# A Conformer trunk on eight cores: rows of the last stages get one output tile per half of the PE array, and the weight queue holds at most three transfers

## The chip, the cores and the metric

The kernel runs on all 8 NeuronCores of one Trainium2 chip; two dies hold four cores each. Every core runs the same program on its own 64 of the 512 tokens, and no core waits for another. The metric is the device time in microseconds (us) of the slowest core; the tables below call it the time. The profile is that of one execution, taken on its slowest core (core 6).

## The reference

A trunk of two layers over 512 tokens plus 16 meta tokens, width 1024, all in float32. Cut to what matters:

```python
for i in range(DEPTH):                                   # DEPTH = 2, D_FF = 2816
    h_res = h_res + 0.5 * swiglu(rms_norm(h_res, ffn1_norm[i]), ffn1_w_in[i], ffn1_w_out[i])
    h = rms_norm(h_res, mix_norm[i])
    proj = h @ w_in[i]                                   # conv GLU in | q | k | v | gates
    y_a = conv_module(proj[..., :o_conv], ...)           # GLU, depthwise conv 31, LayerNorm, silu, projection
    y_b = window_sink_attention(q, k, v, sinks) @ attn_w_out[i]
    h_res = h_res + (gate_a * y_a + gate_b * y_b) @ w_out[i]
    h_res = h_res + 0.5 * swiglu(rms_norm(h_res, ffn2_norm[i]), ffn2_w_in[i], ffn2_w_out[i])
return h_res[:, N_META:]
# swiglu(h, w_in, w_out) = (silu(h @ w_in[:, :D_FF]) * (h @ w_in[:, D_FF:])) @ w_out
```

## The kernel before

**Data and stages.** Activations lie transposed: channels on the 128 partitions, tokens in the free dimension, 8 tiles (KD) of channels. Each core carries 208 columns in the first stages (its own 64 tokens, 128 before them, 16 meta tokens), 144 in the middle, and only its own 64 in the second layer's branches and in the last feed-forward. The work is a list of 215 units (UNITS, number u), each with one block of weights, mostly 1 MB, some 704 KB: feed-forward 0, mixer 0, feed-forwards 1 and 2, mixer 1, feed-forward 3 (LAST: 22 units "in", then 11 units "last"). A mixer's units are glu, k, q, v, gate, then att, conv, merge, four each.

**Order.** Every engine walks through the same list of units, in the order written by hand, and waits on semaphores: `used` (PE is done with unit u's weights), `taken` (DVE has read its sums), `w_in` (weights landed). SyncE (SP) issues the weight transfers in order of units; unit u's transfer waits until the unit that had its buffer before is used. There are 10 buffers at first and 18 from the middle on (MORE_AFTER), so unit u waits for unit u-18 in the last stages.

**Two ways to multiply.** Mostly the weights are stationary in the PE array and tokens stream. In units of mixer 1 with 64 tokens (NARROW, `products`) each 128-wide weight tile is loaded as two halves of 64 columns, each streaming 64 columns of tokens. Units listed in BY_TOKEN (att, three of conv and three of merge of mixer 1, and all of LAST) turn it round: a tile of 128 channels by 64 tokens is stationary and the weights stream, 256 or 512 columns at a time. There `by_token` puts even tiles k into one half of the array's columns (HALVES) and odd k into the other, both for the same outputs, so the two halves hold partial sums:

```python
r = HALVES[k % 2]
return mm(dst[r, :], operand, wt, start=begin, stop=last, ...)
```

After the unit ACT copies the 128x256 sums to `ev` (`token_sums`), and PE adds the halves and turns the result back, by two products with `fold`, a pair of stacked identities (`fold_sums`, called one unit later by `fold_unit`; line L910). For LAST, DVE then scales by the inverse root (`take`, L1354), ACT takes the silu (L663), POOL multiplies (`gated`, L551) into `hs`. Units "last" stream 512 columns into the PSUM tiles `ptr` and `pov`. At the end four copies, four folds, four additions to the residual (L1414) and four output transfers (L487) follow.

In the trace a float32 product shows as two MATMUL rows with a weight load each, a transpose as one.

Of the kernel before, what the change touches and what calls it, by code (L numbers as in the profile page):

```python
# [35 lines left out]
P = 128  # L36
# [50 lines left out]
SLOTS, SPLIT_SLOTS, AHEAD = 10, 3, 2  # L87
LAST = 2 * DEPTH - 1
# [28 lines left out]
def list_units():  # L117
# [19 lines left out]
    for l in range(DEPTH):  # L137
        feed_forward(2 * l)
        for kind, i in MIXER:
# [8 lines left out]
BY_TOKEN = [u for u, w in enumerate(UNITS) if (w.kind, w.at) in (("in", LAST), ("att", DEPTH - 1))  # L148
            or ((w.kind, w.at) in (("conv", DEPTH - 1), ("merge", DEPTH - 1)) and w.i < KD // 2 - 1)]
# [35 lines left out]
for _u, _w in enumerate(UNITS):  # L185
    GROUP_OF[_u] = _n
    _n += not (_w.kind == "last" or _w.kind == "out" and _w.part == 0)
# [46 lines left out]
def build(nc, x, norm_gains, params, qk_gain, sinks, key_mask, token_mask, full, halves_w, out):  # L234
    ctx = ExitStack()
    with ctx:
# [25 lines left out]
        kmask, fold = sb("kmask", [P, 2, KEYS]), sb("fold", [P, CHUNK])  # L262
# [51 lines left out]
        ev = sb("ev", [P, 4, 2 * P], at=sums)  # L314
# [25 lines left out]
        ev_done, folded, low_done, gu_done = sem("ev_done"), sem("folded"), sem("low_done"), sem("gu_done")  # L340
# [102 lines left out]

        def inner_tile(s, t):

            return (hs if s == LAST else hp)[:, t, :]

# [7 lines left out]
        @block.sync  # L455
        def _(sp):
            sp.dma_start(norm_rows[:, :, :], norm_gains).then_inc(norms_in, 16)
            first = full[UNITS[0].source, :, :, :]
            for n, b in enumerate(FIRST_PARTS):
                if n < 2:  # L460
                    k = slice(n * KD // 2, (n + 1) * KD // 2)
                    sp.dma_start(resid[:, k, :], x[:, k, :]).then_inc(x_in[n], 16)
                sp.dma_start(weights(0)[:, b, :], first[:, b, :]).then_inc(first_in[n], 16)
            for u, w in enumerate(UNITS):
                before = UNIT_BEFORE[u]
                if u == 0:
                    continue
                if u == AHEAD:
                    sp.dma_start(qk[:, :], qk_gain).then_inc(small_in, 16)
                    sp.dma_start(sink[:, :], sinks).then_inc(small_in, 16)  # L470
                    sp.dma_start(kmask[0:1], key_mask).then_inc(small_in, 16)
                    sp.dma_start(kmask[HD:HD + 1], key_mask).then_inc(small_in, 16)
                    sp.dma_start(tmask[:, :], token_mask).then_inc(small_in, 16)
                    sp.dma_start(prm[:, :, :], params).then_inc(par_in, 16)
                if u in MORE_FROM:
                    sp.wait_ge(used, MORE_AFTER[MORE_FROM.index(u)] + 1)
                if before is not None:
                    if before in SPLIT_OF:
                        sp.wait_ge(lo_done, SPLIT_OF[before] + 1)
                    else:  # L480
                        sp.wait_ge(used, before + 1)
                src = (full if w.blocks == BLOCKS else halves_w)[w.source, :, :, :]
                sp.dma_start(weights(u)[:, 0:w.blocks, :], src).then_inc(w_in[SLOT_OF[u]], 16)
            for q in range(KD // 2):
                sp.wait_ge(taken, group("last", LAST, 0) + q + 1)
                m = slice(2 * q, 2 * q + 2)
                sp.dma_start(out[:, m, :], resid[:, m, cols(MINE)]).then_inc(fin_out, 16)  # L487
            sp.wait_ge(fin_out, 16 * KD // 2)
# [3 lines left out]
        def _(pool):  # L492
# [62 lines left out]
            for u, w in enumerate(UNITS):  # L555
                kind, at, i = w.kind, w.at, w.i
                if at == LAST and kind in ("in", "last"):
                    if 2 <= u - LAST0 <= KF + 1:
                        gated(at, u - LAST0 - 2)
                elif kind == "in":  # L560
# [26 lines left out]
        def _(act):  # L587
# [22 lines left out]
            def token_sums(slot, src):  # L610

                func(ev[:, slot, :], src, ACT.Copy).then_inc(ev_done, 1)
# [29 lines left out]
            def root(name, w):  # L642
# [4 lines left out]
                if name[0] == "norm" and name[1] % 3 == 1:  # L647
# [4 lines left out]
                         scale=1.0 / D)  # L652
                func(std[:, 0:w], pstat[:, 0:w], ACT.Sqrt, bias=eps1[:, :], scale=1.0 / D).then_inc(std_done, 1)
# [135 lines left out]
            for u, w in enumerate(UNITS):  # L789
# [3 lines left out]
                if u in TOKEN_OF:  # L793
                    n = TOKEN_OF[u]
                    act.wait_ge(used, u + 1)
                    if n >= 2:
                        act.wait_ge(folded, n - 1)
                    token_sums(n % 2, pscore[:, n % 2, 0:2 * P])
                if at == LAST and kind in ("in", "last"):
# [3 lines left out]
                    if 2 <= t <= KF + 1:  # L803
                        silu(at, t - 2)
                    if u + 1 == len(UNITS):
                        act.wait_ge(used, u + 1)
                        act.wait_ge(folded, len(BY_TOKEN))
                        for q in range(KD // 2):
                            token_sums(q, (ptr, pov)[q // 2][:, q % 2 * 2 * P:(q % 2 + 1) * 2 * P])
# [76 lines left out]
        def _(pe):  # L886
# [12 lines left out]
            def by_token(dst, operand, k, wt, begin, last):  # L899

                r = HALVES[k % 2]
                return mm(dst[r, :], operand, wt, start=begin, stop=last, skip_group_check=True)  # L902

            def fold_sums(n, slot, o):

                pe.wait_ge(par_done, 4)
                pe.wait_ge(ev_done, n + 1)
                pe.wait_ge(taken, o - BANKS + 1)
                for t in range(2):
                    ins = mm(po[:, o % BANKS, t * CHUNK:(t + 1) * CHUNK], ev[:, slot, t * P:(t + 1) * P], fold[:, :],  # L910
                             start=True, stop=True)
                ins.then_inc(folded, 1)

            def fold_unit(u):

                if u in TOKEN_OF:
                    fold_sums(TOKEN_OF[u], TOKEN_OF[u] % 2, GROUP_OF[u])

            def token_unit(u, operand, before):
# [3 lines left out]
                if n >= 2:  # L923
                    pe.wait_ge(ev_done, n - 1)
                for k in range(KD):
                    if before:
                        before(k)
                    wt = weights(u)[:, 2 * k:2 * k + 2, :].rearrange("p t n -> p (t n)")
                    ins = by_token(pscore[:, n % 2, 0:2 * P], operand(k), k, wt, k < 2, k >= KD - 2)
                return ins  # L930

            def last_unit(u, w):

                i = w.i
                pe.wait_ge(w_in[SLOT_OF[u]], 16 * USE_OF[u])
                if i == 0:
                    pe.wait_ge(o_done, len(BATCHES[0]) + len(BATCHES[1]))
                for half in range(2):
                    for k in (2 * i, 2 * i + 1):
                        pe.wait_ge(h_done, LAST * KF + k + 1)  # L940
                        b = k % 2 * KD + half * KD // 2
# [3 lines left out]
                fold_unit(u - 1)  # L945
                if u + 1 == len(UNITS):
                    for q in range(KD // 2):
                        fold_sums(len(BY_TOKEN) + q, q, GROUP_OF[u] + q)
# [73 lines left out]
            def stat(name, w):  # L1022
# [5 lines left out]
                if r:  # L1028
                    pe.wait_ge(std_done, r)
                ins = mm(pstat[:, 0:w], ones[:, :], acc[:, 0:w], start=True, stop=True)  # L1030
# [111 lines left out]
            for u, w in enumerate(UNITS):  # L1142
# [4 lines left out]
                if kind in ("in", "out") and u not in TOKEN_OF:  # L1147
# [9 lines left out]
                if (kind, i) in (("glu", 0), ("in", 0)):  # L1157
# [18 lines left out]
                if (kind, i) in (("glu", 0), ("in", 0)):  # L1176
# [14 lines left out]
                fold_unit(u - 1)  # L1191
# [3 lines left out]
        def _(dve):  # L1195
# [43 lines left out]
            def inverse(name, w):  # L1239

                dve.wait_ge(std_done, ROOT_OF[name] + 1)
                if name[0] == "norm" and name[1] % 3 == 1:
                    a, z = KEY_COLS[name[1] // 3][0], OWN
                    nc.vector.reciprocal(trms[a:z, 0:1], tstd[a:z, 0:1])
                    nc.vector.reciprocal(trms[0:NT - OWN, 1:2], tstd[0:NT - OWN, 1:2])
                a = NORM_COLS[name[1]][0] if name[0] == "norm" else 0
# [94 lines left out]

            def take(u):
# [3 lines left out]
                if u in TOKEN_OF:  # L1346
                    dve.wait_ge(folded, TOKEN_OF[u] + 1)
                else:
                    dve.wait_ge(used, u + 1)
                if kind == "in":  # L1350
                    n, g = width(STAGE_COLS[at]), at * KF + i
                    dve.wait_ge(h_done, g - 1)
                    src = po[:, GROUP_OF[u] % BANKS, :] if u in TOKEN_OF else wide_bank(u, 0)
                    tt(gu[:, g % 2, :, 0:n], src[:, 0:2 * n].rearrange("p (t n) -> p t n", t=2),  # L1354
# [38 lines left out]
            dve.wait_ge(const_done, CONSTS)  # L1393
            tt(fold[:, :], ident[:, 0:CHUNK], ident[:, CHUNK:], ALU.add).then_inc(par_done, 1)
# [3 lines left out]
            dve.wait_ge(par_done, 4)  # L1398

            for u, w in enumerate(UNITS):  # L1400
# [5 lines left out]
                if at == LAST and kind in ("in", "last"):  # L1406
                    if u == LAST0:
                        inverse(("norm", norm_of(w)), width(STAGE_COLS[at]))
                    if u + 1 == len(UNITS):
                        for q in range(KD // 2):  # L1410
                            dve.wait_ge(folded, len(BY_TOKEN) + q + 1)
                            r = resid[:, 2 * q:2 * q + 2, cols(MINE)]
# [96 lines left out]
def laid_out(f):  # L1509
# [12 lines left out]
    def by_row(name, l, c0, c1):  # L1522
        return np.stack([block(name, l, 0, KD, c) for c in (c0, c1)], axis=2).reshape(P, BLOCKS, P)

    full, halves = [], []
    for u, w in enumerate(UNITS):
        l, i = (w.at // 2 if w.kind in ("in", "out", "last") else w.at), w.i
        ffn = f"ffn{w.at % 2 + 1}"
        if w.kind == "in" and w.at == LAST:
            full.append(by_row(f"{ffn}_w_in", l, i * P, FF + i * P))  # L1530
# [16 lines left out]
        else:  # L1547
            name = {"conv": "conv_w_out", "att": "attn_w_out", "merge": "w_out"}[w.kind]
            full.append((by_row if u in TOKEN_OF else pair)(name, l, 2 * i * P, (2 * i + 1) * P))
# [56 lines left out]
```

## Time and profile before

| | |
|---|---|
| time, median of 3 runs (lowest, highest) | 807.92 us (807.19, 808.06) |
| time of the profiled execution | 809.45 us |
| its span on the slowest core, core 6 | 807.9 us |
| spans of the eight cores | 799.7 to 807.9 us |
| mean granted clock of PE by core | 0.989 to 0.993 |
| PE busy, PE loads busy | 770.6 us (95%), 708.1 us (88%) |
| DVE, ACT, POOL busy | 314.1, 304.3, 186.5 us |
| moved by DMA, mean rate | 212.81 MB, 263 GB/s |

Read it like this: PE is busy nearly all the time, but a busy PE is the sum of stages with different limits. The stages that the change touches are the last: on core 6 mixer 1's att, conv and merge from about 694 us, LAST's units "in" from 726, "last" from 781, and the end from 801. All times of the rows are counted from the span's start.

### The profile page before, as it was taken

What the parts mean: (1) busy time and instruction counts of PE and PEld (TensorE: products, weight loads), DVE (VectorE), ACT (ScalarE), POOL (GpSimd) and SP (SyncE); (2) the same over time, 40 slices, a digit from 0 to 9 for tenths busy, and PEclk for the clock granted to TensorE, in tenths of its full rate; (3) what the DMA queues carried; (4) which work ended last, traced back from release to release, by engine and by line L of the source; (5) the groups of instructions that cost most, each with busy time, mean ns of one, the idle gap of its engine ahead of it and who ended that gap; (6) DMA issues with size and microseconds to landing.
All of it is one profiled execution on the core that took longest, in us unless ns stands there. A gap on an engine that the chain in (4) does not pass through costs nothing.

```text
span 807.9 us, 19499 instructions; the slowest of 8 cores (799.7 to 807.9 us)
## 1 busy us (share of the span) xinstructions
PE 770.6 (95%) x6824; PEld 708.1 (88%) x6824; DVE 314.1 (39%) x796; ACT 304.3 (38%) x780; POOL 186.5 (23%) x411
## 2 busy tenths in 40 slices
PE   4999999999999999999999999999999697799997
PEld 4999999999989889999999999999999667576653
DVE  3988877742764973221111111111112737321110
ACT  5665555423687875020000011000003769613210
POOL 3211111210576561011110001111001536301110
PEclk9999999999999999999999999999999999899999
DMA  8999446889656456899656999655999997999980
GB/s 245 343 342 328 164 147 193 286 262 330 213 190 210 158 190 231 273 316 342 237 182 212 328 342 345 226 194 184 292 344 344 346 318 248 307 327 347 344 294 14
DMA packets 33763, 212.81 MB, mean 263 GB/s; under 512 B 5250, under 2 KB 5508, under 8 KB 12420
## 3 DMA queue, kind: packets, MB, share of 16 engines
q1 hardware_dynamic: 33348, 211.20, 77.9%
q8 instruction: 57, 0.93, 0.5%
q14 instruction: 38, 0.31, 0.1%
q10 hardware_dynamic: 320, 0.36, 0.1%
HBM read 210.92 MB, written 0.26 MB: 261 GB/s over the span
## 4 chain that ended last, share of the span: by engine, by line
PE 87%; issue 4%; DVE 3%; ACT 3%; POOL 1%; DMA 1%; ACTq 0%; SPq 0%; DVEq 0%; POOLq 0%
PE po L895 35%; PE pscore L895 10%; PE pscore L902 7%; PE po L972 6%; PE ptr L895 5%; PE pscore L972 4%; PE po L974 3%; PE po L910 3%; PE pscore L974 2%; PE ptr L972 2%; PE po L1018 1%; PE ptr L902 1%; PE pov L902 1%; DMA wts<-in_full 1%; POOL acc L513 1%
## 5 line engine op out<-in xcount | busy, mean ns | idle before, releaser
L526 POOL TENSOR_TENSOR cv<-cv,tapped 128x174 f32<-128x174 f32 (+1 forms) x240 | 98.3, 448 | 93.2 <-ACT tapped L751 93.0
L895 PE MATMUL po<-xg,wts 128*128 128x144 f32 (+2 forms) x608 | 84.7, 300 | 0.1
L1209 DVE TENSOR_TENSOR wlo<-wts,whi 128x2048 fp32r<-128x2048 f32 (+1 forms) x37 | 74.1, 2004 | 23.9 <-ACT whi L596 23.6
L895 PEld LDWEIGHTS po<-xg,wts 128*128 128x128 f32 x608 | 82.3, 190 | 0.9 <-issue 0.2
L663 ACT ACTIVATE sg<-gu 128x144 f32<-128x144 f32 (+2 forms) x88 | 27.9, 319 | 145.5 <-DVE gu L1354 144.9
L751 ACT ACTIVATE tapped<-ub,prm 128x174 f32<-128x174 f32 (+1 forms) x240 | 78.7, 387 | 4.6 <-POOL cv L526 1.9
L596 ACT ACTIVATE whi<-wts 128x2048 fp32r<-128x2048 f32 (+1 forms) x37 | 62.5, 1688 | 23.9 <-PE po L974 11.4
L895 PE MATMUL po<-xc,wts 128*64 128x64 f32 (+2 forms) x1024 | 65.1, 247 | 6.3 <-issue 6.3
L895 PEld LDWEIGHTS po<-xc,wts 128*64 128x64 f32 (+1 forms) x1024 | 63.2, 154 | 7.7 <-issue 7.0
L1281 DVE SCALAR_TENSOR_TENSOR pstat<-ub,prm,pstat 128x174 f32<-128x174 f32 (+1 forms) x232 | 61.3, 340 | 0.1
L630 ACT ACTIVATE sq<-resid 128x144 f32<-128x144 f32 (+2 forms) x48 | 14.3, 323 | 124.2 <-DVE resid L1452 40.6
L972 PE MATMUL po<-xw,whi 128*128 128x416 f32 x184 | 58.2, 376 | 2.3 <-DVE wlo L1218 2.3
L1354 DVE TENSOR_TENSOR gu<-po,rms 128x128 f32<-128x128 f32 (+1 forms) x42 | 15.6, 371 | 114.8 <-PE po L895 68.9
L551 POOL TENSOR_TENSOR hp<-sg,gu 128x144 f32<-128x144 f32 x44 | 21.4, 488 | 150.8 <-ACT sg L663 150.8
L513 POOL TENSOR_TENSOR acc<-acc,sq 128x144 f32<-128x144 f32 (+3 forms) x48 | 31.4, 654 | 104.4 <-ACT sq L630 100.8
L974 PE MATMUL po<-xw,wlo 128*128 128x208 f32 x184 | 48.5, 264 | 0.0
L895 PE MATMUL pscore<-xc,wts 128*128 128x144 f32 x352 | 44.4, 286 | 0.0
L895 PEld LDWEIGHTS pscore<-xc,wts 128*128 128x128 f32 x352 | 43.7, 190 | 0.0
L972 PEld LDWEIGHTS po<-xw,whi 128*128 128x128 f32 x184 | 35.6, 194 | 3.1 <-issue 2.7
L895 PE MATMUL po<-xc,slot_m 128*64 128x94 f32 (+2 forms) x512 | 31.3, 253 | 6.3 <-issue 6.3
L551 POOL TENSOR_TENSOR hf<-sg,gu 128x208 f32<-128x208 f32 x22 | 15.7, 713 | 92.2 <-ACT sg L663 92.2
L895 PEld LDWEIGHTS po<-xc,slot_m 128*64 128x64 f32 (+1 forms) x512 | 30.4, 156 | 6.7 <-issue 6.7
(262 smaller groups left out, 1464.7 us busy)
## 6 DMA issues: line engine op xcount, KB each, us to landing
wts<-in_full SPq DMA_DIRECT2D x112, 1024.0 KB, 11.5
slot_h<-in_full SPq DMA_DIRECT2D x30, 1024.0 KB, 12.2
wts<-in_halves_w SPq DMA_DIRECT2D x35, 704.0 KB, 4.2
slot_m<-in_full SPq DMA_DIRECT2D x18, 1024.0 KB, 10.7
slot_x<-in_full SPq DMA_DIRECT2D x6, 1024.0 KB, 13.8
slot_m<-in_halves_w SPq DMA_DIRECT2D x6, 704.0 KB, 4.9
slot_h<-in_halves_w SPq DMA_DIRECT2D x5, 704.0 KB, 4.1
slot_x<-in_halves_w SPq DMA_DIRECT2D x2, 704.0 KB, 4.0
```

Source lines behind the costliest of these rows:

```text
L513: tt(acc[:, 0:w], first if m == 1 else acc[:, 0:w], tile, ALU.add).then_inc(acc_done, 1)
L526: tt(mb[l].cv[:, j, 0:w], mb[l].cv[:, j, 0:w], mb[l].tapped[:, n % TAPPED, 0:w], ALU.add).then_inc(tap_added, 1)
L551: tt(dst, sg[:, n % 2, 0:w], gu[:, n % 2, 1, 0:w], ALU.mult).then_inc(h_done, 1)
L596: func(whi[:, s % SPLIT_SLOTS, 0:w.blocks, :], weights(u)[:, 0:w.blocks, :], ACT.Copy).then_inc(hi_done, 1)
L663: func(sg[:, n % 2, 0:w], gu[:, n % 2, 0, 0:w], ACT.Silu).then_inc(silu_done, 1)
L751: func(mb[l].tapped[:, n % TAPPED, 0:w], src, ACT.Identity, scale=scale).then_inc(tap_scaled, 1)
L895: ins = mm(dst[f, :], weights(u)[:, b, f], operand(k), start=begin and n == 0, stop=last and n == len(blocks) - 1, skip_group_check=True)
L902: return mm(dst[r, :], operand, wt, start=begin, stop=last, skip_group_check=True)
L972: mm(dst[:, 0:2 * c], whi[:, s, b, :], operand[:, k, 0:2 * c], start=begin, stop=False, skip_group_check=True)
L974: ins = mm(dst[:, 0:c], wlo[:, s, b, :], operand[:, k, 0:c], start=False, stop=last, skip_group_check=True)
L1209: tt(wlo[:, s, 0:n, :], weights(u)[:, 0:n, :], whi[:, s, 0:n, :].bitcast(F32), ALU.subtract)\
L1281: tap_step[j] = step(stt(partial, src, scale, partial, ALU.mult, ALU.add))
```

## The change

In the units by token the two halves of the array hold different outputs instead of partial sums, so that nothing is left to add: a transpose with the identity replaces the fold. For att, conv and merge (`token_unit`) each tile of tokens is loaded into both halves, and each half streams the 128 weight columns of its own output tile. LAST's units "in" work in pairs (`pair_unit`): a pair makes two tiles of gate and up, one in each half; its first unit multiplies by tiles k = 0 to 3, its second by 4 to 7 (the weights are laid out anew to fit). ACT takes the silu of a pair straight from PSUM with a scale per token (`silu_pair`), DVE multiplies (`h_pair`), PE turns the pair by one transpose (`turn_pair`), ACT copies it to `hs` (`take_pair`). POOL's `gated` is gone there. The sum of squares ahead of LAST comes after the second unit instead of the first, as one value per token. Units "last" write `ptr` alone, 512 columns in each half.

Apart from that, SP issues unit u's transfer only when that of unit u-3 has landed (IN_FLIGHT).

```diff
+IN_FLIGHT = 3
-BY_TOKEN = [u ... if (w.kind, w.at) in (("in", LAST), ("att", DEPTH - 1)) or (conv or merge of DEPTH - 1, w.i < KD // 2 - 1)]
+BY_TOKEN = [u for u, w in enumerate(UNITS) if w.at == DEPTH - 1
+            and (w.kind == "att" or w.kind in ("conv", "merge") and w.i < KD // 2 - 1)]
...
+                if u >= IN_FLIGHT:
+                    sp.wait_ge(w_in[SLOT_OF[u - IN_FLIGHT]], 16 * USE_OF[u - IN_FLIGHT])
                 sp.dma_start(weights(u)[:, 0:w.blocks, :], src).then_inc(w_in[SLOT_OF[u]], 16)
...
+            def silu_pair(p):
+                act.wait_ge(used, LAST0 + 2 * p + 2)
+                if p == 0:
+                    act.wait_ge(rms_ready, ROOT_OF["norm", 3 * DEPTH - 1] + 1)
+                if p >= 2:
+                    act.wait_ge(h_rows, p - 1)
+                func(sg[:, p % 2, 0:P], pair_sums(p, 0), ACT.Silu, scale=trms[:, 0:1]).then_inc(silu_rows, 1)
+            def take_pair(p):
+                act.wait_ge(h_turned, p + 1)
+                func(hs[:, 2 * p:2 * p + 2, :], turned_pair(p)..., ACT.Copy).then_inc(hs_there, 1)
...
-                    for t in range(2):
-                        ins = mm(po[:, o % BANKS, ...], ev[:, slot, t * P:(t + 1) * P], fold[:, :], ...)
+                nc.tensor.transpose(po[:, o % BANKS, 0:P], ev[:, slot, :], ident[:, :]).then_inc(rows_turned, 1)
...
             def token_unit(u, operand, before):
-                    wt = weights(u)[:, 2 * k:2 * k + 2, :].rearrange("p t n -> p (t n)")
-                    ins = by_token(pscore[:, n % 2, 0:2 * P], operand(k), k, wt, k < 2, k >= KD - 2)
+                    for t, r in enumerate(HALVES):
+                        ins = mm(pscore[r, n % 2, 0:P], operand(k), weights(u)[:, t * KD + k, :], ...)
+            def pair_unit(u, w):
+                p, part = w.i // 2, w.i % 2
+                pe.wait_ge(w_in[SLOT_OF[u]], 16 * USE_OF[u])
+                if p >= 2:
+                    pe.wait_ge(h_rows, p - 1)
+                for k in range(part * KD // 2, (part + 1) * KD // 2):
+                    if p == 0:
+                        pe.wait_ge(x_ready, norm_of(w) * KD + k + 1)
+                    for f, r in enumerate(HALVES):
+                        ins = mm(pscore[r, p % 2, 0:2 * P], normed(norm_of(w), k, cols(MINE)), wt, ...)
+                ins.then_inc(used, 1)
+                if w.i == 1:
+                    stat(("norm", norm_of(w)), width(STAGE_COLS[w.at]))
+                if part == 0 and p:
+                    turn_pair(p - 1)
+            def turn_pair(p):
+                pe.wait_ge(h_rows, p + 1)
+                nc.tensor.transpose(turned_pair(p), gu[:, p % 2, 0, 0:P], ident[:, :]).then_inc(h_turned, 1)
...
             def last_unit(u, w):
-                        ins = by_token((ptr, pov)[half], inner_tile(LAST, k), k, wt, k < 2, k >= KF - 2)
+                        ins = mm(ptr[r, :], inner_tile(LAST, k), wt, start=k == 0, stop=k == KF - 1, ...)
...
+            def h_pair(p):
+                dve.wait_ge(silu_rows, p + 1)
+                stt(gu[:, p % 2, 0, 0:P], pair_sums(p, 1), trms[:, 0:1], sg[:, p % 2, 0:P], ALU.mult, ALU.mult)
```

The copies to `ev` shrink from 256 to 128 columns, and at the end there are two of 256 columns instead of four, then four transposes.

## Rows read from the trace of the kernel before

**Rows 1.** Windows by stage, core 6: PE, PEld, DVE, ACT, POOL busy, PEclk, DMA share, GB/s.

```profile
646.00:693.00 47.00, 37.38 (x726) 30.29 (x723) 25.15 (x114) 34.18 (x126) 23.41 (x79) 0.94 0.88 286
693.00:726.00 33.00, 32.74 (x366) 23.49 (x365) 7.87 (x36) 12.52 (x37) 3.19 (x10) 0.93 0.97 318
726.00:781.30 55.30, 54.73 (x440) 34.79 (x439) 7.72 (x27) 15.03 (x49) 7.37 (x23) 1.00 0.99 344
781.30:801.20 19.90, 19.88 (x93) 6.66 (x92) 0.58 (x2) 0.72 (x4) 0.96 (x3) 1.00 0.15 63
```

**Rows 2.** Chain of waits, three pieces of it: start, us, what.

```profile
703.43 0.59 PE po L910 x4
704.02 1.88 PE pscore L902 x16
...
799.46 0.86 PE ptr L902 x4
```

**Rows 3.** PE's groups by form from 730 to 781 us, the folds.

```profile
L910 PE MATMUL po<-fold,ev 128*128 128x64 f32 x82 | 13.6, 287 | 0.0
```

**Rows 4.** Timeline at LAST's start: start, us, engine, what, idle before it.

```profile
726.15 2.50 PE L902 MATMUL pscore<-wts,xc 128*64 128x256 f32 x16
...
729.22 0.41 PE L1030 MATMUL pstat<-acc,ones 128*128 128x64 f32 x2 [0.56 <-POOL acc L513]
...
729.76 1.28 ACT L653 ACT_TABLE_LOAD   x1 [0.57 <-PE pstat L1030]
...
731.47 0.55 DVE L1248 RECIPROCAL rms<-std 128x64 f32<-128x64 f32 x1 [3.60 <-ACT std L653]
```

**Rows 5.** Root and reciprocal of one column: ns min/median/max, first and last start.

```profile
L649 ACT ACTIVATE tstd<-pstat,eps x2: 258/260/261, 185.4 to 613.9; 128x1 f32<-128x1 f32 x1, 64x1 f32<-64x1 f32 x1
L1244 DVE RECIPROCAL trms<-tstd x2: 159/162/164, 186.3 to 614.8; 128x1 f32<-128x1 f32 x1, 64x1 f32<-64x1 f32 x1
```

**Rows 6.** Timeline of PE, the transposes in attention (four, to the next product).

```profile
670.47 0.30 PE L1107 MATMUL ptr<-ident,pw 128*128 128x128 f32 x1 [1.33 <-DVE pw L1327]
...
671.03 0.23 PE L1082 MATMUL pscore<-mask,pick 64*128 64x144 bf16 x2
```

**Rows 7.** Timeline of PE, two narrow units of mixer 1.

```profile
678.86 2.04 PE L895 MATMUL po<-xc,slot_h 128*64 128x64 f32 x64
680.72 2.04 PE L895 MATMUL po<-xc,wts 128*64 128x64 f32 x64
```

**Rows 8.** PE's waits (total, times, longest), and two pieces of the chain.

```profile
PE po L895 <- issue: 12.6, 5, 4.2
...
641.86 3.62 issue
...
689.06 4.17 issue
```

**Rows 9.** DMA queues from 643 to 645 us: packets, MB, share.

```profile
q8 instruction: 1, 0.02, 3.0%
```

**Rows 10.** SP's issues at 698.91 and 763.64, with KB and us to landing.

```profile
698.91 0.33 SPq L483 DMA_DIRECT2D slot_x<-in_full  x1
...
slot_x<-in_full SPq DMA_DIRECT2D x1, 1024.0 KB, 6.4
...
763.64 0.33 SPq L483 DMA_DIRECT2D slot_h<-in_full  x1
...
slot_h<-in_full SPq DMA_DIRECT2D x1, 1024.0 KB, 22.6
```

**Rows 11.** Issues from 630 to 650 and from 683 to 684 us, us to landing.

```profile
wts<-in_full SPq DMA_DIRECT2D x5, 1024.0 KB, 15.7
...
wts<-in_full SPq DMA_DIRECT2D x1, 1024.0 KB, 8.8
```

**Rows 12.** Timeline at the end.

```profile
802.71 0.29 DVE L1414 SCALAR_TENSOR_TENSOR resid<-po,resid 128x128 f32<-128x128 f32 x1 [18.38 <-PE po L910]
803.08 1.95 SPq L487 DMA_DIRECT2D out<-resid  x4
```

More of the change, by code:

```diff
@@ L186 @@
     GROUP_OF[_u] = _n
-    _n += not (_w.kind == "last" or _w.kind == "out" and _w.part == 0)
+    _n += not (_w.kind == "last" or (_w.kind, _w.at) == ("in", LAST) or _w.kind == "out" and _w.part == 0)
 def list_banks():
@@ L442, in all_keys, with pair_sums, turned_pair @@
             return key_cols(l, *KEY_COLS[l])
+        def pair_sums(p, part):
+            return pscore[:, p % 2, part * P:(part + 1) * P]
+        def turned_pair(p):
+            return pov[:, p % 2 * P:(p % 2 + 1) * P]
         def inner_tile(s, t):
@@ L556, in _ @@
                 kind, at, i = w.kind, w.at, w.i
[L557 to L560, printed above, removed]
+                if kind == "in" and at < LAST:
                     if at in PLAIN_IN:
@@ L652, in root @@
                          scale=1.0 / D)
+                if name == ("norm", 3 * DEPTH - 1):
+                    func(tstd[:, 0:1], pstat[:, T_STAT:T_STAT + 1], ACT.Sqrt, bias=eps1[:, :], scale=1.0 / D)\
+                        .then_inc(std_done, 1)
+                    return
                 func(std[:, 0:w], pstat[:, 0:w], ACT.Sqrt, bias=eps1[:, :], scale=1.0 / D).then_inc(std_done, 1)
@@ L897, in products, with turn_rows, turn_unit @@
                 return ins
[L899 to L907, printed above, removed]
-                pe.wait_ge(taken, o - BANKS + 1)
-                for t in range(2):
[L910 to L914, printed above, removed]
+            def turn_rows(slot, o):
+                pe.wait_ge(taken, o - BANKS + 1)
+                nc.tensor.transpose(po[:, o % BANKS, 0:P], ev[:, slot, :], ident[:, :]).then_inc(rows_turned, 1)
+            def turn_unit(u):
                 if u in TOKEN_OF:
-                    fold_sums(TOKEN_OF[u], TOKEN_OF[u] % 2, GROUP_OF[u])
+                    pe.wait_ge(rows_out, TOKEN_OF[u] + 1)
+                    turn_rows(TOKEN_OF[u] % 2, GROUP_OF[u])
             def token_unit(u, operand, before):
@@ new lines, in pair_unit @@
+            def pair_unit(u, w):
[7 more added lines that the diff above has]
+                    for f, r in enumerate(HALVES):
+                        b = k % (KD // 2) * 4 + f * 2
+                        wt = weights(u)[:, b:b + 2, :].rearrange("p b n -> p (b n)")
+                        ins = mm(pscore[r, p % 2, 0:2 * P], normed(norm_of(w), k, cols(MINE)), wt, start=k == 0,
+                                 stop=k == KD - 1, skip_group_check=True)
+                ins.then_inc(used, 1)
[3 more added lines that the diff above has]
+                    turn_pair(p - 1)
@@ L938, in last_unit @@
[L938 to L941, printed above, removed]
+                pe.wait_ge(hs_there, w.i + 1)
+                for k in (2 * w.i, 2 * w.i + 1):
+                    for f, r in enumerate(HALVES):
+                        b = k % 2 * KD + f * KD // 2
                         wt = weights(u)[:, b:b + KD // 2, :].rearrange("p m n -> p (m n)")
-                        ins = by_token((ptr, pov)[half], inner_tile(LAST, k), k, wt, k < 2, k >= KF - 2)
+                        ins = mm(ptr[r, :], inner_tile(LAST, k), wt, start=k == 0, stop=k == KF - 1,
+                                 skip_group_check=True)
@@ L1029, in stat @@
                     pe.wait_ge(std_done, r)
+                if name == ("norm", 3 * DEPTH - 1):
+                    for r in HALVES:
+                        ins = mm(pstat[r, T_STAT:T_STAT + 1], acc[:, 0:w], ones[:, 0:1], start=True, stop=True)
+                    ins.then_inc(stat_ready, 1)
+                    return
                 ins = mm(pstat[:, 0:w], ones[:, :], acc[:, 0:w], start=True, stop=True)
@@ L1146, in _ @@
                     continue
-                if kind in ("in", "out") and u not in TOKEN_OF:
+                if kind == "in" and at == LAST:
+                    pair_unit(u, w)
+                    continue
+                if kind in ("in", "out"):
                     (wide_unit if u in SPLIT_OF else plain_unit)(u, w)
@@ L1190, in _ @@
                     stat(("var", at), CONV_W[at])
-                fold_unit(u - 1)
+                turn_unit(u - 1)
         @block.vector
@@ L1245, in inverse @@
                     nc.vector.reciprocal(trms[0:NT - OWN, 1:2], tstd[0:NT - OWN, 1:2])
+                if name == ("norm", 3 * DEPTH - 1):
+                    nc.vector.reciprocal(trms[:, 0:1], tstd[:, 0:1]).then_inc(rms_ready, 1)
+                    dve.wait_ge(rms_ready, ROOT_OF[name] + 1)
+                    return
                 a = NORM_COLS[name[1]][0] if name[0] == "norm" else 0
```

83 lines of the change are left out of this document (47 added, 36 removed).

## The prediction

> **What bounds the kernel now.** I read the page first (PE busy 95% of the span), then the windows by stage, because an average over stages says little. From 726 to 801 us PE is busy without a break at the full clock, 2.4 GHz [rows 1], and the chain of waits runs through PE alone: a unit of 16 rows takes 1.88 us, the fold after it 0.59 [rows 2]. So LAST is bound by PE, and a fold costs its whole length. The second thing to see is that DMA is close behind. It moves 344 GB/s at a share of 0.99 until 781 us, then falls to 0.15 [rows 1]. The last weight transfer is issued at 763.64 and lands 22.6 us later, at 786.24; the last unit that needs it starts at 799.46 [rows 2, 10]. The slack is 13.2 us: this is the number that decides how much of PE's gain arrives. Third, in mixer 1 PE stands still five times, 12.6 us together, up to 4.17 at once, with no engine to wait for ("issue") [rows 8]. The window of one such stop holds one packet of the queue of kind "instruction" [rows 9]: I read these as PE waiting for its own instructions.
>
> **The change, part by part.** Negative is a gain, on core 6.
>
> *Folds of att, conv, merge.* Ten units lose a fold of 0.59 us and get a transpose. Four transposes in attention take from 670.47 to 671.03, so 0.14 each [rows 6]; a fold's four rows are 0.15 each [rows 2]. I take 0.15: 10 x (0.15 - 0.59) = -4.4. Bounds for a transpose: 0.11 (a row of it overlapped) and 0.27 (twice its stream, when nothing overlaps at the change of shape), or -4.8 to -3.2.
>
> *Their products.* Sixteen rows of 256 columns become 32 of 128, with 32 loads instead of 16. The trace has no such row, so I bound it. Rows of 512 columns in alternating halves come at 0.86 / 4 = 215 ns [rows 2], which is 512 / 2.4 GHz + 1.7. Narrow rows of 64 columns, with the same alternation and a load each, come at (680.72 - 678.86) / 64 = 29 ns, 64 / 2.4 + 2.4 [rows 7]. A row of 128 is then 53.3 + 1.7 to 2.4 ns, and up to 5.2 if the narrow row's own 2.04 us are taken for its 64; 32 of them are 1.76 to 1.87 us against 16 x (106.7 + 1.7) = 1.73. Per unit +0.03 to +0.14, I take +0.06, by the row nearest in kind: +0.6.
>
> The Trainium skill speaks against this part. "TensorE: Matmul & The Clock Gate" (Part 3, What overlaps and what doesn't) says that a weight load overlaps running products only when they use other groups of rows, and all tiles here use all 128. By that rule the 160 added loads would be paid in full. The narrow rows disagree: 64 loads and 64 products in 1.86 us.
>
> *Folds of LAST.* 82 rows in 51 us are 20.5 folds in 13.6 us of overlapping time [rows 3]; with those at the edges there are 22, 22 x 0.59 = -13.0 on the chain. Eleven transposes come back, 11 x 0.15 = +1.65. A unit that stands between folds takes 1.88 us against 8 x 0.217 = 1.73 of streaming [rows 2], so 0.15 is spent on the change of shape; only every second unit has one now, 11 x -0.15 = -1.65. Sum -13.0. The streaming is unchanged: eight products of 256 columns a unit, four of 512 in "last".
>
> *LAST's start.* Before, unit 0 waits for the last tiles of the residual: it starts at 726.15, and after 0.56 us for POOL and the sum of squares (0.41) unit 1 starts at 729.62 [rows 4]. Of these 3.4 us, 1.88 + 0.41 are work; 1.1 is wait. After, unit 0 needs tiles 0 to 3 alone, so it covers the wait: -1.1. In return the silu of pair 0 now reads the inverse root itself. From the sum of squares on: 0.14, table load 1.28 [rows 4], root 0.26, reciprocal 0.16 [rows 5], silu's table load 1.28 (the same size), silu 0.3, multiplication 0.3, and four hops of 0.1: 4.1 us. PE has unit 2 (1.88) to do, then `turn_pair(0)` stands in its queue and unit 3 behind it: +2.2. If silu's table is loaded ahead of the wait it is +0.9. Net +1.1.
>
> *Later pairs.* Silu, multiplication and three hops are 1.0 us, covered by the 1.88 us of the next unit before the transpose asks. If that cover went, all 10 transposes would each wait. ACT's and POOL's saved work is off the path.
>
> *The end.* First addition at 802.71 [rows 12]; it comes three fold rows earlier, -0.3. SP's four issues, 1.95 us, pace the rest.
>
> PE's sum: -4.4 + 0.6 - 13.0 + 1.1 - 0.3 = -16.0.
>
> *The weights.* The last unit would start 15.7 us earlier, at 783.8. Its weights land at 786.24. From the landing at 698.91 + 6.4 = 705.3 to 786.2 there are 26 transfers, 80.9 us, 3.11 each [rows 10], and the queue is full, so buffers that come free sooner don't help. PE therefore waits some 2.5 us in the last three units, and 13.4 of the 16.0 us arrive.
>
> *Three under way.* SP now waits for the landing of u-3 ahead of issue u; behind it stand all later issues and the four outputs, and PE waits for what they bring. Two transfers, some 6 us, are still moving then, so the queue doesn't run dry. Still, from 693 to 726, where a landing of 6.4 us means two under way at first [rows 10], DMA moves 318 GB/s at a share of 0.97, against 344 later with up to seven (22.6 / 3.11) [rows 1]. Bounds for the 26 transfers: 0 (rate kept) and +4.8 (26 x 1.049 MB at 318 GB/s is 85.7 us). I take 3.18 us each, +1.8, nearer to the full rate because the shallow stretch is also held up by buffers. On the other side instructions may come sooner. Bounds: -12.6 (all five stops go) and 0. For 0 speaks that a stop of 4.17 came where a transfer landed after 8.8 us, so three at most under way, and one of 3.62 where it took 15.7, so five [rows 8, 11]; the depth didn't decide. I take -1.3. Net +0.5.
>
> The skill's "Runtime: NRT & Kernel Launch" (Instruction fetch mechanics) calls the fetch of instructions hidden behind dispatch; by that the cap gives nothing here and the sum is +1.8. The stops of 12.6 us say that it isn't hidden in this kernel.
>
> Sum: -13.4 + 0.5 = -12.9. The profiled execution took 809.45 us, 1.5 around its span of 807.9; 809.45 - 12.9 = 796.5. The median of the runs is 1.5 below that execution, so the forecast for the median is 795.0 us.
>
> **The rivals.**
> *Instructions arrive in time.* The cap takes most of the stops away. PE reaches LAST up to 12.6 us earlier, and transfers start earlier, since DMA has gaps there: from 646 to 693 it moves 286 GB/s where it can do 344, 47 x (1 - 286 / 344) = 8 us [rows 1]. The weights give back at most these. Time down to 794.5 (807.9 - 13.4) - 8 = 786.5. For it: the packet in the stop [rows 9]. Against: depth didn't decide.
> *The shallow queue is slower.* At 318 GB/s for the rest, landing 4.8 us later: 794.5 + 4.8 = 799.3; with no relief and a longer first silu up to 802.
> *Loads aren't hidden.* A fold's four loads of 128 columns take 0.15 us each, so 64 columns some 0.07; 160 more loads +11. PE's sum is -5, and the weights no longer bind: 803. This is the rule of "TensorE: Matmul & The Clock Gate" named above; the narrow rows speak against it [rows 7].
> *Halves don't overlap, slower.* If two different streams from one tile loaded twice ran one after the other, a row of 256 would take 213 ns instead of 108: 22 units x 16 x 0.105 = +37, ten units +17, "last" +19. 16 us are lost from about 20 ns more a row on. Time some 865. Against: before, the halves already stream different weights at 108 ns.
> *It does nothing.* If the weights had bound LAST already, only the end would move: 807.6. The slack of 13.2 us excludes it nearly.
>
> **How the numbers follow.** As summed, 793 to 798: 0.55. Instructions in time, 786 to 792: 0.17. Shallow queue, 798 to 802: 0.15. Loads paid, some 803: 0.04. Slower by halves, or by pairs that wait for silu more than 1.5 us each: 0.06. Nothing: 0.03. The likeliest gives 795.0. Range 788 to 801: it leaves out the ends of the instruction and queue cases and the three last. A measurement tells 0.2% (1.6 us) from no change: faster 0.91, same 0.03, slower 0.06.
>
> **What would show it.** No L910; one transpose row of about 0.15 us on the chain every two units in LAST, pairs about 3.8 us apart. Att units still near 1.9 us. One stop of about 2 us ahead of the first `turn_pair`, with two table loads in it. PE waiting for DMA in the last units, ending within 0.3 us of the last landing near 787. Landings at most 9 to 10 us after issue. Stops for "issue" in mixer 1 still 8 to 13 us. Wrong would be: no wait for weights at the end, stops gone, or landings spaced over 3.3 us.

## The result, and the profile after

| | before | after |
|---|---|---|
| time, median of 4 runs each, side by side (lowest, highest) | 807.63 us (807.19, 808.06) | 796.32 us (793.72, 797.27) |
| ratio, with its 95% interval | | 0.9856 (0.9841 to 0.9871) |
| time of the profiled execution, its slowest core | 809.45 us, core 6 | 796.69 us, core 4 |
| spans of the eight cores | 799.7 to 807.9 us | 787.4 to 795.1 us |

The forecast was 795.0 us. Executions in which the cores of one die took longer, at a lower clock, than those of the other are left out of every time and ratio here.

Read the windows by stage first, core 4 after the change, which answer to [rows 1]. The columns are the same: PE, PEld, DVE, ACT, POOL busy, PEclk, DMA share, GB/s.

```profile
693.00:723.10 30.10, 29.54 (x483) 25.86 (x480) 7.95 (x36) 11.47 (x37) 3.18 (x10) 0.93 0.99 318
723.10:769.76 46.66, 44.12 (x369) 27.26 (x370) 5.00 (x17) 10.08 (x27) 1.31 (x4) 0.96 0.99 346
769.76:789.20 19.44, 19.31 (x90) 6.77 (x85) 0.35 (x1) 0.68 (x3) 0.00 (x0) 1.00 0.65 241
```

LAST's units "in" take 46.66 us instead of 55.30, and now PE is idle in them for 2.54 us and PEclk, the granted clock, is 0.96 of the full 2.4 GHz instead of 1.00. In the units "last" DMA works on at a share of 0.65 where it was 0.15 before: PE has moved close to the weights.

The chain of waits on the same core answers to [rows 2]: start, us, what.

```profile
704.44 1.90 PE pscore L950 x32
706.34 0.26 PE po L932
...
721.69 0.54 issue
...
723.11 3.60 PE pscore L966 x32
...
731.10 0.30 PE pov L981
731.39 5.29 PE pscore L966 x32
736.68 0.26 PE pov L981
736.94 3.60 PE pscore L966 x32
...
769.76 1.72 PE ptr L991 x8
771.48 0.26 PE pov L981
771.74 17.35 PE ptr L991 x80
```

A unit of att takes 1.90 us with twice the loads, 1.88 before [rows 2], and the fold of 0.59 is a block of 0.26. A pair of LAST (two units) takes 3.60 and its transpose 0.26, so 3.86 a pair where two units and two folds took 4.94 [rows 2]. One pair, the first after the first transpose, takes 5.29.

Why it does is in the timeline around the first transpose, which answers to [rows 4] (start, us, engine, what, idle before it):

```profile
726.55 0.23 PE L1083 MATMUL pstat<-ones,acc 128*64 128x1 f32 x4
726.63 1.93 PE L966 MATMUL pscore<-wts,xc 128*64 128x256 f32 x16
726.92 1.28 ACT L679 ACT_TABLE_LOAD   x1 [2.14 <-PE pstat L1083]
...
728.22 0.26 ACT L679 ACTIVATE tstd<-pstat,eps 128x1 f32<-128x1 f32 x1
728.58 0.16 DVE L1306 RECIPROCAL trms<-tstd 128x1 f32<-128x1 f32 x1 [3.82 <-ACT tstd L679]
728.82 1.28 ACT L631 ACT_TABLE_LOAD   x1 [0.34 <-DVE trms L1306]
730.12 0.37 ACT L631 ACTIVATE sg<-pscore,trms 128x128 f32<-128x128 f32 x1
730.60 0.35 DVE L1410 SCALAR_TENSOR_TENSOR gu<-pscore,trms,sg 128x128 f32<-128x128 f32 x1 [1.85 <-ACT sg L631]
...
731.10 0.30 PE L981 MATMUL pov<-ident,gu 128*128 128x128 f32 x1 [2.54 <-DVE gu L1410]
```

PE has unit 2 to do (726.63), then stands for 2.54 us until the multiplication that waits for two table loads. After that stop the granted clock falls. Windows of core 4, the pair behind the stop and one that follows:

```profile
731.40:736.60 5.20, 5.20 (x32) 2.93 (x32) 0.35 (x1) 0.64 (x2) 0.00 (x0) 0.67 0.97 340
737.00:741.00 4.00, 4.00 (x35) 2.42 (x37) 0.35 (x1) 0.74 (x3) 0.00 (x0) 1.00 0.97 365
```

0.67 is a mean over a stretch at 1.2 GHz and one at 2.4. The pair takes 5.29 - 3.60 = 1.69 us longer for it. On core 3 alone the clock stayed up; its units "in" took 44.9 us, those of the other seven 46.4 to 46.6.

The last weights, by SP's timeline and the table of issues of that stretch (us to landing last):

```profile
775.68 0.33 SPq L496 DMA_DIRECT2D slot_h<-in_full  x1
...
slot_h<-in_full SPq DMA_DIRECT2D x1, 1024.0 KB, 8.2
```

They land at 783.9; the last unit starts some 3 us later, at 787.2. In [rows 10] such a transfer took 22.6 us and its unit followed 13.2 us after the landing. PE's stops for "issue" in mixer 1, answering to [rows 8], and the end, answering to [rows 12]:

```profile
PE po L925 <- issue: 12.4, 8, 3.3
...
790.22 1.14 DVE L1484 SCALAR_TENSOR_TENSOR resid<-po,resid 128x128 f32<-128x128 f32 x4 [19.11 <-PE po L932]
790.59 2.75 SPq L500 DMA_DIRECT2D out<-resid  x4
```

One core is one sample, and the slowest core is another one in each execution. The table below gives means over the eight cores of each profiled execution: from the first product of LAST, of "last" and so on in each trace, the stops being idle times of PE over 0.3 us that nothing in the profile ends. Mixer 1 is counted here up to att, and "after it" is the time from the last product of "last" to the end. Slack is the start of the last unit less the last landing; spacing is the distance of the last 26 landings.

| us | stops in mixer 1 | att to LAST | "in" | "last" | after it | last landing | slack by core | spacing |
|---|---|---|---|---|---|---|---|---|
| before | 10.4 | 30.45 | 55.18 | 19.84 | 6.5 | 782.5 | 11 to 14 | 3.10 |
| after | 11.1 | 28.50 | 46.32 | 19.47 | 6.2 | 781.0 | 1.4 to 3.3 | 3.08 |
| e1_cap_only | 11.5 | 30.43 | 55.18 | 19.84 | 6.6 | 784.5 | 11 to 12 | 3.14 |
| e2_halves_only | 11.4 | 28.46 | 45.26 | 20.17 | 6.4 | 782.7 | 0.2 on six | 3.14 |
| e3_late_turn | 11.8 | 28.47 | 43.05 | 23.03 | 6.5 | 784.1 | 0.2 on all | 3.13 |
| e4_turn_twice | 10.4 | 28.08 | 46.97 | 19.98 | 5.8 | 783.6 | 0.2 to 1.8 | 3.12 |
| e5_half_last | 10.7 | 28.59 | 46.09 | 19.48 | 6.3 | 768.6 | 14 to 16 | |
| e6_half_last_late_turn | 10.3 | 28.40 | 43.05 | 19.51 | 6.5 | 768.4 | 9 to 13 | |
| e7_half_mixer | 7.6 | 28.44 | 46.34 | 19.74 | 6.2 | 778.0 | 0.2 to 2.7 | 3.10 |
| e8_two_in_flight | 10.1 | 27.30 | 47.09 | 35.27 | 6.4 | 797.5 | 0.2 on all | 3.43 |

### The profile page after: what moved, and what is told of

The parts are those of the page before. It is cut to its first block, busy times and chain, and to the rows that moved or that the text cites. A ratio compares the mean times of both kernels' runs of the same rounds, so it can differ in the third digit from the quotient of the medians.

```text
span 795.1 us, 19538 instructions; the slowest of 8 cores (787.4 to 795.1 us)
## 1 busy us (share of the span) xinstructions
PE 756.7 (95%) x6867; PEld 704.0 (89%) x6867; DVE 310.8 (39%) x784; ACT 297.9 (37%) x756; POOL 179.6 (23%) x389
## 4 chain that ended last, share of the span: by engine, by line
PE 87%; issue 4%; ACT 3%; DVE 3%; DMA 1%; POOL 1%; ACTq 0%; SPq 0%; DVEq 0%; POOLq 0%
PE po L925 36%; PE pscore L925 11%; PE po L1023 6%; PE ptr L925 5%; PE pscore L966 5%; PE pscore L1023 5%; PE po L1025 3%; PE pscore L950 3%; PE ptr L991 2%; PE pscore L1025 2%; PE ptr L1023 2%; DMA wts<-in_full 1%; PE po L1069 1%; ACT tapped L780 1%; PE ptr L1025 1%
## 5 line engine op out<-in xcount | busy, mean ns | idle before, releaser
L925 PE MATMUL po<-xg,wts 128*128 128x144 f32 (+2 forms) x608 | 84.7, 300 | 0.0
L692 ACT ACTIVATE sg<-gu 128x144 f32<-128x144 f32 (+1 forms) x66 | 22.4, 342 | 142.7 <-DVE gu L1424 142.7
L606 ACT ACTIVATE whi<-wts 128x2048 fp32r<-128x2048 f32 (+1 forms) x37 | 62.4, 1687 | 25.3 <-PE po L1025 11.4
L925 PE MATMUL po<-xc,wts 128*64 128x64 f32 (+2 forms) x1024 | 66.8, 253 | 5.0 <-issue 5.0
L925 PEld LDWEIGHTS po<-xc,wts 128*64 128x64 f32 (+1 forms) x1024 | 64.9, 160 | 6.4 <-issue 5.6
L1424 DVE TENSOR_TENSOR gu<-po,rms 128x288 f32<-128x288 f32 x20 | 9.2, 458 | 69.2 <-PE po L925 69.2
L1025 PEld LDWEIGHTS po<-xw,wlo 128*128 128x128 f32 x184 | 36.0, 196 | 0.0
```

The lines of the kernel that those rows point to most:

```text
L606: func(whi[:, s % SPLIT_SLOTS, 0:w.blocks, :], weights(u)[:, 0:w.blocks, :], ACT.Copy).then_inc(hi_done, 1)
L925: ins = mm(dst[f, :], weights(u)[:, b, f], operand(k), start=begin and n == 0, stop=last and n == len(blocks) - 1, skip_group_check=True)
L1025: ins = mm(dst[:, 0:c], wlo[:, s, b, :], operand[:, k, 0:c], start=False, stop=last, skip_group_check=True)
```

## The experiments

**Each part alone.** e1 is the kernel before with the cap:

```diff
+IN_FLIGHT = 3
...
+                if u >= IN_FLIGHT:
+                    sp.wait_ge(w_in[SLOT_OF[u - IN_FLIGHT]], 16 * USE_OF[u - IN_FLIGHT])
                 src = (full if w.blocks == BLOCKS else halves_w)[w.source, :, :, :]
```

> The kernel before with the cap of three transfers alone. Theory A (the cap does nothing here; the gain is the halves'): 806 to 809 us, the stops of PE for 'issue' in mixer 1 as before, 8 to 12.6 us a core, landings at most 10 us after issue, last weights still about 13 us ahead of their unit. Rival B (instructions come sooner with fewer transfers under way): 799 to 805 us, stops down by 3 us or more. Rival C (a shallow queue moves less): the last landing 2 us or more later than 782.5 us on the mean of the cores, but no later end, since the slack of 13 us takes it.

Measured: 808.58 us against 808.28 of before, ratio 1.0002 (0.9991 to 1.0014). The cap binds, for SP waits for landings instead of buffers (core 1 of e1, SP's waits; total, times, longest):

```profile
SPq L484 <- DMA wts<-in_full: 185.3, 72, 5.1
```

Still it changes no time: spacing 3.14 against 3.10, stops 11.5 against 10.4, which is the scatter between executions. The last landing came 2.0 us later than in before (784.5 against 782.5), the mark that rival C had set, and with 11 us of slack this run's time couldn't show such a delay. But PE too reached "last" 1.0 us later in it, and e2 below says the opposite: without the cap the landing comes 1.7 us later than with it (782.7 against 781.0).

e2 is the changed kernel without the cap:

```diff
-IN_FLIGHT = 3
+IN_FLIGHT = 1000
```

> The changed kernel without the cap. Theory A: 794 to 798 us, as the changed kernel; 26 last transfers at 3.05 to 3.12 us each with and without. Rival B: slower by 2 to 8 us. Rival C: faster by 1 to 2 us, since the last weights land earlier, though only if PE waits for them, which the trace of the changed kernel doesn't show.

Measured: 796.15 us, ratio 0.9858 (0.9838 to 0.9877). The whole gain is that of the halves. In the profiled execution six of eight cores kept the clock in LAST ("in" 44.9 us each) and all six then waited for weights, the last unit 0.2 us behind the last landing.

**The turn one unit later.** With the first transpose behind unit 3 instead of unit 2, PE has another unit to do while silu comes:

```diff
-                if part == 0 and p:
+                if part == 1 and p:
                     turn_pair(p - 1)
```

> The changed kernel with each pair's transpose issued one unit later, so that PE has two units (3.6 us) instead of one to do while the first pair's root, tables and silu run. Theory A (PE's stop of 2.54 us ahead of the first transpose, and the half clock after it, 1.7 us, are the price of that chain): the stop falls to 0.3 to 0.8 us, the clock stays at full speed, PE comes 3.5 to 4 us earlier to the last units, and their weights, which land 1.4 to 3.3 us ahead of use in the changed kernel, take 0.5 to 2 us of it back: 792.5 to 794.5 us. Rival D (the chain isn't what PE waits for, or the late transpose makes ScalarE late for the next pair): stop as long as before, 796 us or more.

Measured: 797.18 us, ratio 0.9861 (0.9844 to 0.9877), no faster than the change: a miss. PE did what was expected, its waits on core 3 (total, times, longest):

```profile
PE ptr L991 <- DMA slot_h<-in_full: 2.3, 2, 1.5
PE ptr L991 <- DMA wts<-in_full: 1.6, 2, 1.3
...
PE pov L981 <- DVE gu L1410: 0.8, 1, 0.8
```

The stop is 0.8 instead of 2.5 us, the clock stays up on all eight cores, and "in" falls by 3.3 us to 43.05. But "last" grows by 3.5 us: new waits for weights, which are the two rows above. The chain of this core ends in transfers, each three units behind the one before it, as the cap makes them:

```profile
757.38 10.45 DMA wts<-in_full
...
767.89 9.58 DMA wts<-in_full
...
777.54 9.27 DMA slot_h<-in_full
786.81 0.24 issue
787.05 1.95 PE ptr L991 x8
```

**Weights taken away, with and without the late turn.** That the weights took the gain back can be tested by making them early. Both kernels load only half of each block of the units "last":

```diff
+                part = w.blocks // 2 if w.kind == "last" else w.blocks
-                sp.dma_start(weights(u)[:, 0:w.blocks, :], src).then_inc(w_in[SLOT_OF[u]], 16)
+                sp.dma_start(weights(u)[:, 0:part, :], src[:, 0:part, :]).then_inc(w_in[SLOT_OF[u]], 16)
```

> The changed kernel, with only the first half of each weight transfer of the 11 units "last" (the second half of these blocks is not loaded, so PE multiplies by what the buffers held). About 17 us of transfers (5.5 times 3.08) go from the end of the queue. Theory A (PE's stop of 2.54 us at the first turn and the half clock after it set the time of the changed kernel as much as the weights do): little moves, 795 to 796.5 us, ratio 0.983 to 0.987, with "in" at about 46.3 us and "last" at 19.5 as in the changed kernel. Rival B (the weights alone set the end in most executions of the changed kernel): 793 to 794.5 us.

Measured: 797.12 us (796.59 to 797.51), ratio 0.9873 (0.9855 to 0.9890): 0.6 us above what was expected at its highest, and the same as the change by the interval, though the weights now land 13.6 us or more ahead of the last unit. PE alone sets this time too.

> The late turn together with the halved transfers of the units "last" (the same half isn't loaded). Theory A (the weights took back what the late turn gave): the last units no longer wait, "in" stays at 43.1 us and "last" falls from 23.0 to 19.5, so 792 to 793.5 us, some 3 us below the kernel with the halved transfers alone and 4 below the late turn alone. Rival B (the late turn's gain is lost elsewhere, in the sums at the end or in more stops in mixer 1): the time stays at 795.5 to 797.5, and "last" stays above 22 us though no weight is late.

Measured: 792.94 us (792.58 to 794.01), ratio 0.9821 (0.9807 to 0.9836), 0.0052 x 807.7 = 4.2 us below e5, with intervals that don't touch. PE on core 7, timeline at the first transpose:

```profile
727.20 1.90 PE L967 MATMUL pscore<-slot_m,xc 128*64 128x256 f32 x16
729.91 0.30 PE L982 MATMUL pov<-ident,gu 128*128 128x128 f32 x1 [0.81 <-DVE gu L1411]
```

"in" is 43.05 as in e3, "last" 19.51 as in the change. So the late turn is worth some 3 to 4 us, and with all the weights to load the last landing keeps it. In the change both limits stand within some 3 us of each other: taking one away alone (e3, e5) gives nothing, both together give some 3 us (ratio 0.9821 against 0.9856, intervals that don't touch).

**What the block of a transpose costs.** e4 repeats each row of LAST's transposes:

```diff
+                nc.tensor.transpose(turned_pair(p), gu[:, p % 2, 0, 0:P], ident[:, :])
                 nc.tensor.transpose(turned_pair(p), gu[:, p % 2, 0, 0:P], ident[:, :]).then_inc(h_turned, 1)
```

> The changed kernel with each pair's transpose issued twice into the same place, one look. Theory A (a transpose block of 0.26 us is one row of 0.11 and 0.15 for the change of shape): the block grows to 0.37 us, the units in stay at 1.80. Rival E (each transpose costs the whole 0.26 us): 0.52 us a block, 11 x 0.26 = 2.9 us more between LAST's start and the end.

Measured: 796.33 us in one run. The chain on core 4:

```profile
735.50 0.26 PE pov L981
735.76 0.11 PE pov L982
735.87 3.60 PE pscore L966 x32
```

A second row costs 0.11 us. So of the block of 0.26, 0.11 is the transpose and 0.15 the change of shape between the products and it. The time of the whole kernel can't show this, as the last weights stand close behind; "in" does: it took 47.6 us on the cores with the lower clock, 46.5 in the change, which is ten rows of 0.11 more.

**What delays PE's instructions.** e7 loads half of those weights of mixer 1 that go to the first ten buffers, so that less moves beside the instructions:

```diff
+                part = w.blocks // 2 if UNIT_OF["glu", 1, 0, 0] <= u < LAST0 and SLOT_OF[u] < SLOTS else w.blocks
-                sp.dma_start(weights(u)[:, 0:w.blocks, :], src).then_inc(w_in[SLOT_OF[u]], 16)
+                sp.dma_start(weights(u)[:, 0:part, :], src[:, 0:part, :]).then_inc(w_in[SLOT_OF[u]], 16)
```

> The changed kernel, with only the first half of those weight transfers of mixer 1 that go to the first ten buffers (the other half of these blocks is not loaded); nothing else changes, neither instructions nor waits. About half the weight traffic of the stage is gone. Theory A (the stops for issue in mixer 1 are the time of an instruction transfer that queues behind weight packets): the stops, 11.1 us a core on average, fall to 6 us or less, and the time falls by 4 us or more. Rival B (they are the instruction transfer's own latency, whatever moves beside it): the stops stay at 10 to 12 us and the time within 2 us of the changed kernel.

Measured: 792.33 us in one run, 4.0 below the change's median. The rate of core 4 from 620 to 690 us falls from 320 GB/s (the change) to this (last column); over the eight cores it falls from 320 to 232, by 28% and not by the half that was expected:

```profile
620.00:690.00 70.00, 60.29 (x1246) 52.97 (x1242) 41.84 (x184) 52.28 (x187) 37.12 (x127) 0.97 0.67 219
```

Its stops for "issue":

```profile
PE po L926 <- issue: 7.4, 5, 3.5
```

Over eight cores the stops fall from 11.1 to 7.6 us (4.4 to 9.5 by core, against 9.2 to 12.6), and mixer 1 up to att from 84.7 to 81.4: the same 3.3 to 3.5 us. This is one execution, but the nine others of the table lie between 10.1 and 11.8. So the stops depend on the weight traffic; about two thirds stay with a good quarter of it gone. Neither theory has it alone.

The DMA packets in the traces say what the stops are. A core gets 11 packets of the queue q8, kind "instruction", in mixer 1 up to att, 16 KB each. In the ten traces of the table there are 435 stops, and every one ends 0.85 to 1.62 us after such a packet has landed, by the median of each run 1.3 to 1.4 us. So PE does wait for its instructions there. Of the change's 11.1 us a core, 7.0 lie behind the packet's landing and 4.1 ahead of it. In e7 these are 5.0 and 2.6, mostly because there are 35 stops on the eight cores instead of 47; the 1.4 us behind the landing stay. What makes up those 1.4 us stays open.

e8 and e9 change the depth instead of the amount:

```diff
-IN_FLIGHT = 3
+IN_FLIGHT = 2
```

> The changed kernel with IN_FLIGHT = 2. Theory A (what delays the instructions is the amount that moves beside them, not how many transfers wait in the queue): with two under way the weights still move at nearly the full rate, 3.1 to 3.3 us a transfer at the end, and the stops in mixer 1 stay at 10 to 12 us a core; the time 796 to 801 us, by how much the spacing grows over 26 transfers (0.1 us each is 2.6). Rival B (instructions wait behind the weight packets that were issued before them, so a shallower queue helps from some depth on): stops of 8 us or less at two.

Measured: 810.88 us in one run, 14.6 us above the change, outside what was expected. The stops stay at 10.1 us, as theory A has it, but the weights pay: 3.43 us a transfer, and "last" takes 35.3 us instead of 19.5. Core 7, from 735 to 800 us:

```profile
735.00:800.00 65.00, 46.99 (x299) 22.79 (x296) 2.46 (x7) 4.82 (x15) 0.00 (x0) 0.97 0.91 295
```

and its transfers in the page's table of issues (us from issue to landing last):

```profile
wts<-in_full SPq DMA_DIRECT2D x112, 1024.0 KB, 6.8
```

e9 has `IN_FLIGHT = 1`.

> The changed kernel with IN_FLIGHT = 1: SP issues a transfer only when the one before has landed. A lone 1 MB transfer took 6.4 us beside another one, so some 4 to 5 us alone: the whole kernel is then bound by the weights, 212 of them in 900 to 1050 us. Theory A: the stops in mixer 1 shrink with the rate (between a third and a half of them go, as with half the traffic), to 5 to 8 us, since PE also has more time while it waits for weights. Rival B: they nearly vanish, under 3 us, because no packet stands ahead of an instruction for long. A third outcome, stops of 10 us or more, would say that the fetch has a latency of its own.

Measured: 1095.88 us in one run, above the range expected. The same row:

```profile
wts<-in_full SPq DMA_DIRECT2D x112, 1024.0 KB, 5.0
```

PE's waits show no stop for "issue" in mixer 1, but each unit there waits for its weights, and instructions can arrive meanwhile: on the stops this run tells nothing. It does price the depth. A lone transfer takes 5.0 us, about 1.9 more than the 3.08 that the last ones need each with three under way. Two take 6.8 / 2 = 3.4 each. Three land some 9.1 us after issue, and a third of that is 3.0, about the spacing without a cap (3.14 in e2). The lone transfer doesn't tell this number: by 5.0 / 3.08 two under way would be enough, and two moved less. The Trainium skill gives a fixed cost of about 2.0 us for a transfer of the GpSimd path ("DMA: Bandwidth & Descriptors", Anatomy of one DMA — SWDGE (gpsimd) path); these transfers are issued by SP, and their 1.9 us are of the same size.

## Why the prediction came out right, and which of its steps failed

The time was 1.3 us above the forecast, well inside the likeliest case's own range (793 to 798). The steps:

- **The folds go, the halves overlap, the loads are hidden: right.** 32 rows of 128 columns with a load each take 1.90 us where 1.88 + 0.06 was predicted. The rule of the Trainium skill that a load overlaps products only in other groups of rows ("TensorE: Matmul & The Clock Gate", Part 3, What overlaps and what doesn't) would have made it some 3.0 by the prediction's own price (16 more loads at 11 / 160 us); this kernel's rows disagree with it, as the narrow ones did [rows 7].
- **The transposes: mis-sized.** 0.15 was taken from attention's [rows 6]; the block is 0.26, of which e4 shows 0.15 to be the change of shape. That was bounded (0.11 to 0.27) and a value near the low end was chosen. Ten units: +1.1 us. In LAST the change of shape was taken as already paid within the unit; a pair takes 3.60 + 0.26 where 3.76 was meant, +0.1 for each of ten pairs.
- **Mixer 1's end: new stops.** After the change 0.7 us of stops for "issue" appear between att and LAST, mean over the cores, none before. With the 1.1 of the transposes that makes 1.8 of the 1.85 us by which att to LAST, 1.95 us shorter, fell behind the forecast of 3.8. e8, whose trace has no such stop there, took 27.30 us instead of 28.50.
- **LAST's start: the stop right, the clock left out.** 2.54 us of stop against 2.2 predicted, with two table loads in it as said. Not foreseen was the lower clock after it: 1.69 us on seven of eight cores. "in" gained 8.86 us instead of the 11.5 that belong to it in the sum (-13.0 + 1.1, less 0.4 for the fold in "last"); of the 2.6 missing, 0.3 are the stop, 1.5 the clock (7/8 of 1.69), 1.0 the pairs, which is 0.2 too much.
- **"PE therefore waits some 2.5 us in the last three units": failed,** and with it one of the signs came that the prediction itself had named as wrong (no wait for weights at the end). On all eight cores of the change the last unit starts 1.4 to 3.3 us behind the landing, because PE came 11.4 us sooner (794.89 to 783.53, means over the cores), not 15.7. The terms above are the step's cause: 1.8 of the 4.3 us in att to merge, 2.6 in "in". What the step said of the landing holds: it stays where it was, between 781 and 784.5 us in before, the change and e1 to e3, without order. And the weights do stand there as a floor: e2 and e3, whose PE was faster, waited for them.
- **The cap, +1.8 and -1.3: both terms nil within the scatter.** Fewer stops would have shown in e1, which gives 0.0 (-0.7 to +1.1 us). Later weights would not, as e1 has 11 us of slack; for them stand the spacing (3.08 with the cap, 3.14 without it in e2) and the equal ratios of the change and e2. The rate of 318 GB/s from 693 to 726 us was put down in part to a shallow queue; with at most three under way DMA moved 346 in LAST, so three under way are not what held it there. That depth doesn't decide the stops was right, and e8 shows it down to two.
- **The end:** -0.3 predicted and measured (6.5 to 6.2), which is no more than the changed kernels differ by among themselves (5.8 to 6.5).

In sum: -11.35 us of PE (with 0.2 from elsewhere) and -0.3 at the end stand where -13.4 + 0.5 had been forecast. PE's terms were 4.3 us too good, but 2.5 us of that had been set aside as a wait for weights, and the cap's 0.5 was not paid; that is why the total is closer than its terms. So the nearness of the total is luck in part: two misses cancel.

The rivals: *instructions arrive in time* falls with e1, and *the shallow queue is slower* with e2 against the change, at this depth. Two transfers under way would have made the second one true, and more (e8). *Loads aren't hidden* and *halves don't overlap* fall with the 1.90 and 3.60 us. *It does nothing* falls with e2.

## What to carry to other kernels

A gain on one engine is worth the slack to the next limit at most; work out both ends, PE's last unit and its last landing, because a second edit to the same engine (the late turn) is then worth nothing until the transfers come sooner too. A cap on transfers under way can cost nothing (here three of 1 MB), and one less can cost the whole gain (two, e8): measure the number itself, since the time of a lone transfer pointed to two. When work is moved to the critical path at a stage's start, count the stop and what the clock does after it.

## What the hardware showed beyond that

- A stop of PE of 2.54 us was followed by a stretch at 1.2 GHz (1.69 us lost) on some cores and not on others: on seven of eight in the change and in e7, six in e5, five in e4 and in e8, two in e2, as the granted clock of each core tells, and in the change, e2, e5 and e7 the time of "in" too (46.3 to 46.6 us, or 44.8 to 44.9). After a stop of 0.81 us at the same place it never came (e3, e6, all sixteen cores). What decides it after the longer stop stays open.
- A change of shape from products to a transpose costs 0.15 us, a further transpose row 0.11. The way back costs about as much: a block of 16 rows of 256 columns takes 1.88 us [rows 2] and one of 32 rows 3.60, so 0.16 of either isn't streaming.
- PE's stops for instructions, each ending some 1.4 us after a 16 KB instruction packet had landed, shrank by a third when the rate from 620 to 690 us shrank from 320 to 232 GB/s, and did not move with the number of transfers under way, from up to seven (e2) to two.
